# One layer of a hybrid decoder on eight cores: blocks of w_in fetched inside the sorted order of the sync engine, x between them, the gate's lora matrix later

## The diff under test

Only the first three blocks of w_in are fetched ahead of the sorted list. The other six became pieces of kind `wi` in the sync engine's order: `wi` i waits for the conversion of block i and fetches block i+3. g_lora_up follows block 3 where it followed block 1; the row of scales and pool_w follow block 4 where they followed block 3; the sample tokens follow block 7 where they followed block 6. DVE converts g_lora_up in the second group of small weights and not in the first. The constants of `cstf` follow block 1 and not block 0. ACT has one more wait before the sample's last square. Nearly all numbers of the tables SHIFT and LATER are new, most by some tenths, so that each engine's order can differ in many places; sorted with the new numbers, the sync engine's order begins: x for tile 2, block 3, block 4, block 5, x for tile 3, block 6, block 7, block 8.

```diff
--- before.py
+++ after.py
...
-                ("wi", 0): -0.105, ("wi", 1): -0.03, ("wi", 2): -0.047, ("wi", 3): 0.016, ("wi", 4): 0.104, ("wi", 5): -0.442, ("wi", 6): -0.272, ("wi", 7): 0.021, ("wi", 8): 0.112,
+                ("wi", 0): -7.692, ("wi", 1): -7.14, ("wi", 2): -9.093, ("wi", 3): -9.929, ("wi", 4): -8.277, ("wi", 5): -7.058, ("wi", 6): -8, ("wi", 7): -8, ("wi", 8): -7.789,
...
-            for b, c0 in enumerate(BLOCKS):
-                if b >= 3:
-                    sp.wait_ge(*DVE_WI.at(b - 3, "c"))
-                sp.dma_start(out=stgw[b % 3][:], in_=w_in_d[:, c0:c0 + WB].rearrange("(c p) n -> p c n", p=128)).then_inc(d_stg[b % 3].sem, 16)
-                if b == 0:
-                    sp.dma_start(out=stgp3[1][:, :], in_=lora12_d[:, :]).then_inc(d_stp[1].sem, 16)
-                    for k, dst in enumerate((identf, honesf, restart)):
-                        sp.dma_start(out=dst[:], in_=cstf_d[:, k * 128:k * 128 + (128 if k < 2 else ST)]).then_inc(d_cf.sem, 16)
-                elif b == 1:
-                    sp.dma_start(out=stgp3[2][:, :], in_=glora_d[:, :]).then_inc(d_stp[2].sem, 16)
-                elif b == 3:
-                    sp.dma_start(out=psrow[:], in_=rows_d[0, 0:512].partition_broadcast(128)).then_inc(d_psr.sem, 16)
-                    sp.dma_start(out=stgp3[0][:, :].rearrange("p (g d) -> p g d", g=4), in_=poolw_d.rearrange("g c d -> c g d")).then_inc(d_stp[0].sem, 16)
-                elif b == 6:
-                    sp.dma_start(out=X1s[0:NS, :], in_=xs_d[:, :]).then_inc(d_xs.sem, 16)
-            sp.dma_start(out=BHR[:].rearrange("p n k -> p (n k)"), in_=bh_d[:, :]).then_inc(d_bhr.sem, 16)
-            sp.dma_start(out=pls_d[:, 0:14, :], in_=spool_d.rearrange("(b j) c -> b j c", j=15)[:, 1:15, :]).then_inc(d_pls.sem, 16)
-            for c in range(2):
-                sp.dma_start(out=xo[c][:, :], in_=w_out_d[c * 128:(c + 1) * 128, :]).then_inc(d_wo[c].sem, 16)
-            sp.wait_ge(*DVE_WI.at(8, "c"))
-            sp.dma_start(out=sprev[0:NS, :], in_=sshift_d[:, 1536:1792]).then_inc(d_spr.sem, 16)
-            for tl in range(2):
-                sp.dma_start(out=splf32[0:120, tl, :], in_=spool_d[tl * 120:(tl + 1) * 120, :]).then_inc(d_spl.sem, 16)
+
+            def fetch_block(b):
+                sp.dma_start(out=stgw[b % 3][:], in_=w_in_d[:, BLOCKS[b]:BLOCKS[b] + WB].rearrange("(c p) n -> p c n", p=128)).then_inc(d_stg[b % 3].sem, 16)
+
+            fetch_block(0)
+            sp.dma_start(out=stgp3[1][:, :], in_=lora12_d[:, :]).then_inc(d_stp[1].sem, 16)
+            fetch_block(1)
+            for k, dst in enumerate((identf, honesf, restart)):
+                sp.dma_start(out=dst[:], in_=cstf_d[:, k * 128:k * 128 + (128 if k < 2 else ST)]).then_inc(d_cf.sem, 16)
+            fetch_block(2)
...
             for p in ORDERS["SP"]:
                 kind, i = p[0], p[1]
-                if kind == "wo":
+                if kind == "wi" and i < 6:
+                    sp.wait_ge(*DVE_WI.at(i, "c"))
+                    fetch_block(i + 3)
+                    if i == 0:
+                        sp.dma_start(out=stgp3[2][:, :], in_=glora_d[:, :]).then_inc(d_stp[2].sem, 16)
+                    elif i == 1:
+                        sp.dma_start(out=psrow[:], in_=rows_d[0, 0:512].partition_broadcast(128)).then_inc(d_psr.sem, 16)
+                        sp.dma_start(out=stgp3[0][:, :].rearrange("p (g d) -> p g d", g=4), in_=poolw_d.rearrange("g c d -> c g d")).then_inc(d_stp[0].sem, 16)
+                    elif i == 4:
+                        sp.dma_start(out=X1s[0:NS, :], in_=xs_d[:, :]).then_inc(d_xs.sem, 16)
+                    elif i == 5:
+                        for c in range(2):
+                            sp.dma_start(out=xo[c][:, :], in_=w_out_d[c * 128:(c + 1) * 128, :]).then_inc(d_wo[c].sem, 16)
+                        sp.dma_start(out=BHR[:].rearrange("p n k -> p (n k)"), in_=bh_d[:, :]).then_inc(d_bhr.sem, 16)
+                        sp.dma_start(out=pls_d[:, 0:14, :], in_=spool_d.rearrange("(b j) c -> b j c", j=15)[:, 1:15, :]).then_inc(d_pls.sem, 16)
+                elif kind == "wi" and i == 8:
+                    sp.wait_ge(*DVE_WI.at(8, "c"))
+                    sp.dma_start(out=sprev[0:NS, :], in_=sshift_d[:, 1536:1792]).then_inc(d_spr.sem, 16)
+                    for tl in range(2):
+                        sp.dma_start(out=splf32[0:120, tl, :], in_=spool_d[tl * 120:(tl + 1) * 120, :]).then_inc(d_spl.sem, 16)
+                elif kind == "wo":
...
-                    dve.tensor_copy(out=GLO[:], in_=stgp3[2][:, :])._wait_ge(*d_stp[2].at(1)).then_inc(sig, 1)
                 elif kind == "wl":
                     sig = DVE_WL.sem
+                    dve.tensor_copy(out=GLO[:], in_=stgp3[2][:, :])._wait_ge(*d_stp[2].at(1)).then_inc(sig, 1)
                     dve.wait_ge(*d_psr.at(1))
                     dve.tensor_tensor(out=POOLW[:].rearrange("p g d -> p (g d)"), in0=stgp3[0][:, :], in1=psrow[:, :], op=ALU.mult)._wait_ge(*d_stp[0].at(1)).then_inc(sig, 1)
...
                 elif kind == "s_out":
+                    act.wait_ge(*d_s1.at(8))
                     act.activation(out=sjunk[0:NS, :], in_=X1s[0:NS, :], func=AF.Square, scale=1.0 / 32, accum_out=sst[0:NS, 13:14])._wait_ge(*DVE_SOUT.at(0, "o1")).then_inc(ACT_SOUT.sem, 1)
```

More of the change, by code:

```diff
@@ L570, in build_program @@
[L570 to L576, removed]
@@ new lines, in build_program @@
+            ("gbn", 0): 0.02,
+            ("gf", 0): 5.054,
+            ("gfin", 0): 0.011,
+            ("gsq", 0): 0.367,
+            ("gvar", 0): -0.04,
+            ("h2", 0): -0.253, ("h2", 1): 0.11, ("h2", 10): 1.098, ("h2", 11): 0.932, ("h2", 12): -0.521, ("h2", 13): -1.176, ("h2", 14): -3.55, ("h2", 15): 0.563, ("h2", 16): -1.043, ("h2", 2): 2.6, ("h2", 3): -0.705, ("h2", 4): 0.567, ("h2", 5): -0.462, ("h2", 6): -1.14, ("h2", 7): -0.961, ("h2", 8): -1.134, ("h2", 9): -0.424,
+            ("kk", 0): -0.039, ("kk", 1): 0.093, ("kk", 2): -0.02, ("kk", 3): -0.022,
@@ new lines, in build_program @@
+            ("neu", 0): -0.041, ("neu", 1): 0.019, ("neu", 2): 0.016, ("neu", 3): -0.038, ("neu", 4): -0.105, ("neu", 5): 0.255,
+            ("norm", 0): -0.001, ("norm", 1): -0.094,
+            ("out", 0): -0.067,
+            ("plt", 0): 0.213,
+            ("pre", 0): 0.05, ("pre", 1): -0.058, ("pre", 2): -0.155, ("pre", 3): 0.191,
+            ("rs", 0): 8.12, ("rs", 1): 7.296, ("rs", 2): 3.787, ("rs", 3): -0.743,
+            ("s_bh", 0): -0.069,
+            ("s_gn", 0): 0.947,
+            ("s_kk", 0): 0.006,
@@ new lines, in build_program @@
+            ("s_lora", 0): 0.411,
+            ("s_norm", 0): -0.394,
+            ("s_out", 0): 0.73,
+            ("s_pmix", 0): 2.533,
+            ("s_pool", 0): 0.34,
+            ("s_sig", 0): 0.345,
+            ("s_st1", 0): -0.417, ("s_st1", 1): -0.166, ("s_st1", 2): -0.27, ("s_st1", 3): -0.071, ("s_st1", 4): -0.325, ("s_st1", 5): -0.365, ("s_st1", 6): -0.846, ("s_st1", 7): 0.977,
+            ("s_st2", 0): 0.121, ("s_st2", 1): -0.227, ("s_st2", 2): 0.15, ("s_st2", 3): -0.317, ("s_st2", 4): 0.409, ("s_st2", 5): 0.407, ("s_st2", 6): -0.092, ("s_st2", 7): 1.747,
@@ L603, in build_program @@
+            ("s_tok", 0): 0.117, ("s_tok", 1): 0.284, ("s_tok", 2): -0.462, ("s_tok", 3): 0.08, ("s_tok", 4): -0.219,
+            ("s_tr", 0): 0.298,
+            ("s_yT", 0): 0.29,
+            ("s_z", 0): 0.353,
             ("sa", 0): 0.091, ("sa", 1): -0.016,
-            ("sig", 0): 0.22, ("sig", 1): 0.302, ("sig", 2): 0.013, ("sig", 3): 0.193,
+            ("sig", 0): 0.245, ("sig", 1): 0.29, ("sig", 2): 0.036, ("sig", 3): 0.188,
             ("tr", 0): 0.334,
-            ("ts", 0): 0.023, ("ts", 1): 0.057, ("ts", 10): -0.254, ("ts", 11): -0.082, ("ts", 12): -0.463, ("ts", 13): 0.272, ("ts", 2): -0.471, ("ts", 3): -0.07, ("ts", 4): 0.232, ("ts", 5): -0.129, ("ts", 6): -0.117, ("ts", 7): 0.175, ("ts", 8): -0.199, ("ts", 9): -0.157,
@@ new lines, in build_program @@
+            ("ups", 0): 0.282, ("ups", 1): -0.648, ("ups", 2): -1.314, ("ups", 3): -0.106,
+            ("w0", 0): 0.244, ("w0", 1): 0.238, ("w0", 10): -0.294, ("w0", 11): -2.599, ("w0", 12): 0.363, ("w0", 13): -0.482, ("w0", 14): -1.085, ("w0", 15): -0.602, ("w0", 2): 1.416, ("w0", 3): -0.722, ("w0", 4): 1.346, ("w0", 5): -0.609, ("w0", 6): -1.081, ("w0", 7): -0.93, ("w0", 8): 1.539, ("w0", 9): 0.459,
+            ("wi", 0): -5.608, ("wi", 1): -4.56, ("wi", 2): 3.014, ("wi", 3): -0.334, ("wi", 4): 1.47, ("wi", 5): -1.95, ("wi", 6): -0.854, ("wi", 7): -0.001, ("wi", 8): -3.131,
@@ new lines, in build_program @@
+            ("wl", 0): -5.579, ("wl", 1): -6.157,
+            ("wo", 0): 1.291, ("wo", 1): 2.612, ("wo", 2): -0.48, ("wo", 3): -0.062, ("wo", 4): -0.996, ("wo", 5): 0.277, ("wo", 6): -1.815, ("wo", 7): -0.991,
+            ("x", 0): 0.226, ("x", 1): 0.029,
```

(72 more changed lines are left out.)

209 lines of the change are left out of this document (82 added, 127 removed).

## What the kernel has to compute

```python
def _layer(x, S0, shift_prev, pool_buf, pos0, norm1_g, w_in, ...):
    h = _rmsnorm(x, norm1_g)
    proj = h @ w_in                      # 1024 x 2304
    pool_out, new_pool = _pool_mixer(proj[..., :POOL_W], pool_buf, pos0, pool_w, pool_scale)
    rwkv_out, new_S, new_shift = _rwkv7_mixer(proj[..., POOL_W:], ..., w_lora_up, a0, a_lora_up, g_lora_up, ...)
    mix = jnp.concatenate([pool_out, rwkv_out], axis=-1).astype(x.dtype) @ w_out
    x = x + mix.astype(x.dtype)
    h2 = _rmsnorm(x, norm2_g)
    x = x + (jnp.square(jax.nn.relu(h2 @ w_up)) @ w_down).astype(x.dtype)

# in _rwkv7_mixer
    w_log = -jax.nn.softplus(-(w0 + jnp.tanh(zw) @ w_lora_up)) - 0.5
    a = jax.nn.sigmoid(a0 + za @ a_lora_up)
    g = jax.nn.sigmoid(zg) @ g_lora_up   # the gate
    ...
    y = (y + bonus.reshape(B, T, RWKV_W)) * g
```

## Where the time went without the edit

| | |
|---|---|
| time, median of 3 runs (range) | 1026.23 us (1024.08 to 1028.93) |
| the profiled execution's own time | 1031.91 us |
| its span on the slowest core (cores 1017.9 to 1030.4) | 1030.4 us |
| PE busy | 915.3 us (89%) |
| DVE busy | 638.2 us (62%) |
| ACT busy | 532.5 us (52%) |
| share of the chain that ended last | PE 65%, DVE 12%, ACT 9%, issue 7%, DMA 6% |
| moved by DMA | 99.94 MB, mean 97 GB/s |

### Its profile

The page is one execution under the profiler, slowest core; times in us unless marked ns, Lnnn a source line. Parts: engine busy times, 40 slices in busy tenths (PEclk is TensorE's granted clock), DMA queues, the critical chain, the costliest instruction groups (busy, mean ns, idle before and its releaser), DMA issues.

```text
span 1030.4 us, 28721 instructions; the slowest of 8 cores (1017.9 to 1030.4 us)
## 1 busy us (share of the span) xinstructions
PE 915.3 (89%) x11747; PEld 535.6 (52%) x11824; DVE 638.2 (62%) x1306; ACT 532.5 (52%) x1094; POOL 182.4 (18%) x247
## 2 busy tenths in 40 slices
PE   2579798998987999998778899999999999999997
PEld 1346565675665766665455445444444444445443
DVE  3784988998899888988665454343324433323466
ACT  2567977787785878786455422411131122223255
POOL 0230434444435424333010000000000000000000
PEclk9779999999999999999888999999999999999999
DMA  8843222212004221032455832531132211100124
GB/s 242 235 154 126 66 76 82 94 64 85 23 24 145 74 74 44 3 98 79 151 166 183 253 115 69 182 104 42 62 123 77 87 42 41 41 21 2 62 85 183
DMA packets 38315, 99.94 MB, mean 97 GB/s; under 512 B 5372, under 2 KB 15514, under 8 KB 38170
## 3 DMA queue, kind: packets, MB, share of 16 engines
q1 hardware_dynamic: 38186, 98.11, 29.7%
HBM read 78.71 MB, written 19.85 MB: 96 GB/s over the span
## 4 chain that ended last, share of the span: by engine, by line
PE 65%; DVE 12%; ACT 9%; issue 7%; DMA 6%; SPq 1%; DVEq 0%; ACTq 0%
PE ps L1453 21%; PE ps L1433 20%; PE ps L1234 5%; PE ps L1414 3%; DMA stgm<-w_down 3%; PE ps L1191 3%; DMA stgw<-w_in 1%; PE ps L1393 1%; DVE WIN L1540 1%; DVE UB L1597 1%; DMA stgp<-g_lora_up 1%; PE ps L1327 1%; PE ps L1252 1%; ACT LW L1859 1%; PE ps L1315 1%
## 5 line engine op out<-in xcount | busy, mean ns | idle before, releaser
L1433 PE MATMUL ps<-H2T,WUP 128*128 128x512 bf16 x997 | 226.9, 379 | 1.6 <-issue 0.2
L1453 PE MATMUL ps<-WDN,actT 128*128 128x512 bf16 x1003 | 225.8, 379 | 2.7 <-ACT WDN L1788 1.6
L1890 ACT ACTIVATE rl<-ps 128x512 bf16<-128x512 f32 x128 | 74.3, 594 | 267.5 <-DVE actT L1657 144.5
L1453 PEld LDWEIGHTS ps<-WDN,actT 128*128 128x128 bf16 x1024 | 99.9, 98 | 121.7 <-issue 2.1
L1433 PEld LDWEIGHTS ps<-H2T,WUP 128*128 128x128 bf16 x1024 | 99.4, 98 | 117.7 <-issue 0.6
L1671 DVE SCALAR_TENSOR_TENSOR X<-ps,rs,X 128x512 f32<-128x512 f32 x128 | 93.1, 747 | 92.5 <-PE ps L1453 92.4
L1657 DVE TENSOR_TENSOR actT<-rl 128x512 bf16<-128x512 bf16 x128 | 52.7, 423 | 155.9 <-PE ps L1453 102.1
L1234 PE MATMUL ps<-hT,WIN 128*128 128x257 bf16 x896 | 123.9, 287 | 27.0 <-DVE hT L1510 8.0
L1234 PEld LDWEIGHTS ps<-hT,WIN 128*128 128x128 bf16 x896 | 86.1, 102 | 54.2 <-issue 16.4
L1820 ACT ACTIVATE TMP<-ps,pder 128x256 f32<-128x256 f32 x112 | 51.7, 472 | 50.2 <-PE ps L1234 49.7
L1602 DVE TENSOR_TENSOR QB<-ps,QB 128x512 bf16<-128x512 f32 x80 | 54.7, 683 | 14.8 <-PE ps L1327 14.7
(11 more groups left out here) (260 smaller groups left out, 1620.9 us busy)
## 6 DMA issues: line engine op xcount, KB each, us to landing
stgm<-w_up SPq DMA_DIRECT2D x32, 512.0 KB, 3.9
stgm<-w_down SPq DMA_DIRECT2D x32, 512.0 KB, 4.2
stgw<-w_in SPq DMA_DIRECT2D x9, 1024.0 KB, 11.2
xin<-x SPq DMA_DIRECT2D x16, 512.0 KB, 4.8
xo<-x SPq DMA_DIRECT2D x16, 512.0 KB, 3.7
x<-xo SPq DMA_DIRECT2D x16, 512.0 KB, 3.0
X<-x SPq DMA_DIRECT2D x16, 512.0 KB, 5.5
y<-X SPq DMA_DIRECT2D x16, 512.0 KB, 2.7
```

Source lines behind the costliest of these rows:

```text
L1433: o = pe.matmul(pb[:, :], lhsT=WUP[fb % 2][:, c, fc * 128:(fc + 1) * 128], rhs=H2T[g][:, c, :], start=(c == 0), stop=(c == 7))
L1453: o = pe.matmul(pb[:, :], lhsT=actT[:, fc, k * 128:(k + 1) * 128], rhs=WDN[fb % 2][:, fc, dh * 512:(dh + 1) * 512], start=(fc == 0), stop= ...
L1890: act.activation(out=rl[o % 2][:, :], in_=PS[B.bank(p)][:, :], func=AF.Relu)._wait_ge(*PE_UP.at(o, "p")).then_inc(ACT_UP.sem, 1)
```

## Measured

The kernel now needs 1.1% more time.

| | before | changed |
|---|---|---|
| time, median of 5 runs each | 1027.84 us | 1040.45 us |
| ratio changed to before | | 1.0109, interval 1.0073 to 1.0146 |
| span of the profiled execution, slowest core | 1030.4 us | 1038.9 us |
| all cores in it | 1017.9 to 1030.4 us | 1027.9 to 1038.9 us |

The kernel is slower by 1.1%, some 11 us.

The account below looks back on a forecast made before the run. The start was taken as bound by w_in's arrival, then DVE. Gain 2.6 us, loss 0 to 2 us to x bytes, 1 to 2 us either way from orders: about 2 us less, 1024 us, range 1017 to 1031 us.

Parts of the forecast that it names:

- The first product with WIN: At the start: without DVE's wait for g_lora_up and its conversion, this product moves forward by 2.4 to 2.8 us.
- An earlier request: Fetch of block 4 of w_in: brings little, as the queue ahead stays as long and DMA share is 0.90.
- early x: x for tiles 2 and 3, not on the chain: frees only the stretch after 63 us, where PE has no room.
- 2.6 us gained and 0 to 2 us lost: At the start: 2.6 us gained at the head, 0 to 2 us lost to the x bytes.
- Perhaps 1 to 2 us either way from the new orders elsewhere: Outside the head: the engines' new orders may gain or lose 1 to 2 us.
- The strongest way to the slower side: x fetches delay blocks 6 to 8 by 4.3 us, head's gain lost: about 1030 us; slower by over 0.5%: 0.14.
- DVE is busy 23.35 of 25 us: From 50 to 75 us in the start: DVE was taken as the bound there, after w_in's arrival.

## Afterwards

### Why the prediction was wrong

The time was put at 1024 us in 1017 to 1031 us; it was 1040.45 us. The main cause is the new orders of the engines' pieces, not the moved fetches: with the new sorting numbers alone in the old kernel it took 1039.31 us, a ratio of 1.0123 to the kernel before; with the new fetches and the old numbers 1026.81 us, 0.9994. (All ratios here are to the kernel before, run beside.)

- The first product with WIN, the converted w_in, was to start 2.4 to 2.8 us earlier because g_lora_up is out of DVE's way: right, and a little small. With the new fetches alone it starts at 19.09 us, before at 22.30 us, 3.2 us earlier.
- An earlier request was to bring little while the DMA engines are full, and early x nothing: this fits. With the new fetches alone the conversion of block 4 is 2.2 us early, that of block 6 no more, and the whole kernel took 1026.81 us beside 1026.78 us. The forecast of 2.6 us gained and 0 to 2 us lost is neither shown nor excluded by that: the interval runs from 2.9 us gained to 1.6 us lost.
- "Perhaps 1 to 2 us either way from the new orders elsewhere": this step failed. The term was 11 to 13 us, all one way. It was mis-sized, and no row of the trace stood behind it: half of the new numbers move by less than 0.09, and that says nothing of which piece then passes which. Three quarters of the places in DVE's order, 779 of 1022, hold another piece.
- The strongest way to the slower side was put in the x bytes, which were to hold back blocks 6 to 8 by 4.3 us, for 1030 us. With the new fetches alone the conversion of block 6 is 0.1 us late and those of blocks 7 and 8 are 0.9 and 0.8 us early. The way that happened was in the orders. It has three parts: the start, in which w_in arrives (to 75 us), the stages (to 500 us), and the end, which is the turn to the MLP and the MLP itself.

First, the start: DVE converts blocks 1, 2, 3, 6 and 7 of w_in later among its pieces. Where a conversion stands behind a follow-up (DVE's work on a product of PE) that waits for that product, a block that has landed is left lying, PE lacks its weights, the buffer is free later and the next fetch starts later: with only these five late, the conversion of block 4, which is none of them, starts 3.6 us later than before, and without that 2.2 us earlier. The prediction had read that DVE is busy 23.35 of 25 us from 50 to 75 us, and it did not ask what DVE's new order does there. With only these five pieces moved back in the old orders the kernel took 1032.99 us, ratio 1.0058 against 0.9994; with only them moved forward in the changed kernel, 1.0065 against 1.0109. PE's waits for WIN were 11.4 us instead of 5.1 to 6.0 us in the first pair. They do not measure the cost, though: they are 20.1 us or a little more on every core of the changed kernel, and the same with the new start numbers alone, which took 1027.89 us, a ratio of 1.0016. Other new numbers of the start give some 4 us back. An estimate finds as much in the clock: over the first 100 us PE was busy at half clock for 7.0 us with all the new start numbers and for 15.7 us with the late conversions alone. So the start as a whole costs some 2 us or nothing: with its old numbers the changed kernel stayed at 1.0112. Most of the loss is in the other two parts.

Second, the middle stages: with the old numbers for them alone the changed kernel took 1031.47 us, a ratio of 1.0055 instead of 1.0109, some 5.5 us less. PE waits 4.2 us for DVE's copy of BK, an operand of the recurrence, on every core with the new numbers and not at all without. The wait is shown; that it makes the loss is not, as PE's whole idle time from 138 to 440 us differs by only 1.5 us (29.3 and 27.8 us).

Third, the end: with the new fetches and new numbers there alone the kernel took 1030.11 us, 4.6 us by the ratios over the new fetches alone. A hole of 1.4 us in PE's MLP, mostly between 900 and 930 us, where ACT stands for a late piece of w_down ahead of work that PE needs, is one piece of it. The rest comes about 500 us, where PE spends more time at half clock (the last section has the numbers); whether the new order causes that by itself, or by waits that it brings, stays open.

The Trainium skill's page "PSUM — Partial Sum Buffer", section "Engine vs sequencer instructions", says that the queues of ScalarE, VectorE and GpSimdE "are strict FIFO". The trace of the changed kernel agrees: ACT's relu of a product of PE starts at 930.65 us, only when the conversion of w_down ahead of it in ACT's order, held 3.48 us by a DMA, is under way (929.69 us).

### What to carry to other kernels

Treat a change of an order as a change of the kernel: before costing the moved fetches, write out each in-order engine's new sequence beside the old and ask which piece now stands behind one that waits for another engine. On the engine that turns landed weights into operands, try the conversion first: a DVE that stood 6.4 us for blocks went with a kernel at 0.9994, and letting the blocks wait cost 6.6 us in the same orders. But price an order by the kernel's time and not by the sum of one wait: PE's 20.1 us of waits for WIN stood in a kernel at 1.0016 too. When a change touches code and orders at once, run the two alone first; here that settled the cause with the first two kernels, and the later ones only divided it.

### What the runs showed of the hardware

PE's granted clock sank to half (1.2 of 2.4 GHz) for longer about the turn from stages to MLP whenever the new end numbers were in. Between 487 and 585 us, summed from the clock records of one execution of each kernel and averaged over the eight cores, it was 11.9 us before, 10.1 us with the new fetches alone, and 11.0 and 13.7 us with the new start numbers or the late conversions; it was 23.5 us in the changed kernel, 23.0 us with the end's numbers alone, and 18.8 to 22.6 us in the other five that had them. Single cores overlap: 6.8 to 23.1 us before, 17.1 to 30.7 us in the changed kernel. PE's idle time in the same stretch went only from 17.0 to 18.5 us (sums of medians over the cores, new fetches alone against the end's numbers alone). So a change in the order of the work went with 12.9 us more at half clock between these two.

What half clock costs can be read from the MLP's 128x512 products where they follow one another: they start 216 ns apart at full clock and 427 ns apart inside the half-clock records. Within these records PE was busy for 8.5 us with the new fetches alone and for 19.2 us with the end's numbers alone (487 to 585 us). An estimate from that: the 10.7 us more at half the rate are some 5 us of work, as large as what the end costs.

A core's whole time at half clock, though, does not rank the kernels: its mean was 59.7 us both before and in the changed kernel, and 43.4 us with the new start numbers alone, at a ratio of 1.0016. In the changed kernel the time that the turn to the MLP adds had been saved earlier: over the first 100 us it was 17.5 us at half clock, and 24.3 us before.
